# Hybrid encoder trunk, one core: the matmuls in TensorE's waits left out, and the first ones cut to 128 columns

## The chip, the core and the metric
The kernel runs on one core of a Trainium2 chip. The metric is the device time of one execution in microseconds (us); a kernel's time is the median of its runs.

## The reference
What is computed, for 256 tokens of 1024 channels in fp32, in two layers:

```
layer A: h += stick_breaking_attention(rms_norm(h) @ w_qkv) @ w_o     # 16 heads of 64
         h += moe(rms_norm(h))
layer B: k, v = rms_norm(h) @ kv_w  (rope on k);  q = rope(rms_norm(h) @ w_q)
         h += sliding_window_attention_with_sinks(q, k, v) @ w_o       # 16 query heads, 2 of k and v
         h += moe(rms_norm(h))
out = rms_norm(h)

moe(x): 4 groups of 8 experts; each token takes the best group and its best 2 experts there
        y += combine[t, e] * (silu(x @ w_gate[e]) * (x @ w_up[e])) @ w_down[e]   # ff width 512
```

All 32 experts' weights of both layers are read, 6 MB an expert. They are nearly all of the 434 MB that the kernel moves.

## The kernel before
**Weights.** SyncE issues all transfers on one queue. Weights come in slots of 2 MB into a ring of 12 slots in SBUF (`load` and `load_quad`, lines 463 to 501). Ahead of a transfer SyncE waits until GpSimd has counted a slot as free (`free`, line 542, the wait on `freed` in line 494), and GpSimd counts when the matmuls that read the slot have signalled. An expert takes three slots: two with gate and up weights, for half of the contraction each, and one with the down weights. Four experts make a quad of 12 slots; a layer has 8 quads, and each layer's loop runs once over them unless an expert has more than 32 tokens. The last slot of a quad is loaded in two halves (`half_landed`, line 498, then line 499).

**The start.** TensorE waits for a tile that GpSimd has set to zero, runs `WARM_START` matmuls of it on itself into a bank of PSUM that nobody reads (line 1155), and then goes to the value projection (`project_v`, line 1159), whose first weights come in four blocks (`FIRST_BLOCKS`).

**Attention A** (lines 1199 to 1275) runs while SyncE fills the ring up with the first slots of the MoE; GpSimd frees the attention's slots one by one.

**A quad on TensorE** (`quad`, line 1330). `gather` (line 1339) multiplies the rows of the tokens by a selection matrix, so that the tokens of the four experts lie side by side. Then, for each expert e of 0 to 3: at odd e `transpose_shares` (line 1377) transposes the weighted selection matrices of two experts; `gate_up(e, 0)` and `gate_up(e, 1)` (line 1353) multiply by the two gate and up slots, each as soon as its own slot has landed (32 records of 256 columns in four groups of array columns); `combine` (line 1326) adds the expert before to the sums in PSUM; ScalarE (silu) and VectorE (product) form the hidden rows; TensorE transposes them (line 1394), ScalarE copies the result (line 699), and the product with the down weights follows (line 1408). At e = 3 its first half waits for the first half of the last slot, and its second half for the second. After the loop comes `combine` for e = 3.

**The matmuls in question.** `warm(bank, count)` (lines 1132 to 1135) issues `count` matmuls of the identity with 256 columns of parameters into columns 256 to 511 of a bank, which nobody reads. `keep_warm(e, i)` calls it at e = 3 alone, with the counts of `WARM_LAST = (3, 3, 0)`: three ahead of gate_up(3, 0), three between it and gate_up(3, 1), none ahead of the last product. An fp32 matmul stands in the profile as two records, so each batch is six records.

**Behind the quads** of layer A, VectorE and ScalarE copy the sums back into h, TensorE transposes the rows (line 1142) and goes on with attention B (lines 1432 to 1508), while SyncE loads its five slots and then the first of layer B's MoE until the ring is full. Behind those of layer B come the final norm on ScalarE, GpSimd and VectorE, and the store.

Of the kernel before, what the change touches and what calls it, by code (L numbers as in the profile page):

```python
# [28 lines left out]
P = 128  # L29
SEQ, D = 256, 1024  # L30
# [14 lines left out]
QUAD = P // CAP  # L45
# [3 lines left out]
SLOTS_QUAD = 3 * QUAD  # L49
N_A, N_B = 8, 5  # L50

WARM_START = 4

FIRST_BLOCKS = ((0, 1), (1, 2), (2, 4), (4, 8))
WARM_LAST = (3, 3, 0)
EPS = 1e-6
OTHER_GROUP = -1.0e30
FAR = 10000.0
# [121 lines left out]
def build(nc, x, x_t, small_in, w_a, w_moe0, w_b, w_moe1, final_norm, out):  # L180
    w_moe = (w_moe0, w_moe1)
    ctx = ExitStack()
    with ctx:
        def sb(name, shape, dt=F32):
            return ctx.enter_context(nc.sbuf_tensor(name, shape, dt))
# [8 lines left out]
        par = sb("par", [P, N_FIXED])  # L194
# [13 lines left out]
        ps = ctx.enter_context(nc.psum_tensor("ps", [P, 8, 512], F32))  # L208

        ident = par[:, A_ID:A_ID + P]  # L210
# [21 lines left out]
        qT = cut(2 * SEQ).rearrange("p (b q) -> p b q", b=2)  # L232
# [63 lines left out]
        B_GU, B_Y, B_HT, B_SEL = 4, 5, 6, 7  # L296
# [104 lines left out]
        def slot(b):  # L401
            return ring[:, b, :]
# [9 lines left out]
        def wait_m(eng, layer, s, its, lit):  # L412

            b = MOE_AT[layer][s]
            here = 16 * (IN_A[b] + layer * IN_B[b] + MOE_AT[layer][0:s].count(b) + 1)
            if layer == 0:
                eng.wait_ge(landed[b], lit * (16 * PER[0][b]) + here)
            else:
                eng.wait_ge(landed[b], its * (16 * PER[0][b]) + lit * (16 * PER[1][b]) + here)
# [709 lines left out]
        def _(pe):  # L1129
            MM = nc.tensor.matmul  # L1130

            def warm(bank, count):

                for _ in range(count):
                    MM(ps[:, bank, 2 * P:4 * P], ident, par[:, 0:2 * P], start=True, stop=True)  # L1135

            def transpose_rows(n):

                for t in range(T):
                    rows_stand(pe, n, t)  # L1140
                    for k in range(KD):
                        last = nc.tensor.transpose(ps[:, xt_bank(n, t) + k // 4, P * (k % 4):P * (k % 4 + 1)],
                                                   h[:, t, P * k:P * (k + 1)], ident)
                    last.then_inc(xt_psum, 1)
# [7 lines left out]

            pe.wait_ge(zeroed, 1)
            for _ in range(WARM_START):
                MM(ps[:, 7, 0:SEQ], qT[:, 0, 0:P], qT[:, 0, :], start=True, stop=True)
            def project_v(half, k, t):

                wv = slot(A_AT[half]).rearrange("p (k n) -> p k n", k=KD)
                return MM(ps[:, 4 + 2 * half + t, :], xTa[:, k, P * t:P * (t + 1)], wv[:, k, :],  # L1159
                          start=k == 0, stop=k == KD - 1)  # L1160
# [38 lines left out]
            for i in range(PAIRS + 3):  # L1199
                if i < PAIRS:  # L1200
# [4 lines left out]
                    for j, stored in enumerate((qt_stored, kt_stored)):  # L1205
                        if m:
                            pe.wait_ge(stored, m)
                        for k in range(KD):
                            c0 = 256 * j + P * (m % 2)
                            last = MM(ps[:, j, 0:SEQ], w[:, k, c0:c0 + P], xT[:, k, :],  # L1210
                                      start=k == 0, stop=k == KD - 1)
# [38 lines left out]
                if 0 <= i - 3 < PAIRS:  # L1250
# [5 lines left out]
                    for kt in range(2):  # L1256
                        for a in range(2):
# [4 lines left out]
                                      start=kt == 0, stop=kt == 1, skip_group_check=True)  # L1262
# [14 lines left out]
            def moe(layer, before):  # L1277
                transpose_rows(1 + 2 * layer)
                pe.wait_ge(prepared, 1)
                for t in range(T):  # L1280
                    xt_stands(1 + 2 * layer, t)

                    for i in range(KD // 2):
                        for u in range(2):
# [3 lines left out]
                                      stop=i == KD // 2 - 1, skip_group_check=True)  # L1288
# [30 lines left out]
                def combine(it, e):  # L1319

                    pe.wait_ge(selt_done, it * (QUAD // 2) + (e // 2 + 1))
                    pe.wait_ge(y_act, it * QUAD + (e + 2))
                    for t in range(T):
                        for c in range(4):
                            r = slice(CAP * c, CAP * (c + 1))
                            last = MM(acc[:, t, c, :], selT[r, e % 2, t, :], yq[r, :], start=False,  # L1326
                                      stop=False, skip_group_check=True)
                    last.then_inc(summed, 1)

                def quad(g, it, lit):  # L1330

                    pe.wait_ge(selg_done, it + (1 + layer))

                    def gather(ks):
                        for k in ks:
                            if k >= 2:
                                pe.wait_ge(xg_done, it * KD + (k - 1))
                            for t in range(T):
                                last = MM(ps[:, B_XG[k % 2], 0:QUAD * CAP], h[:, t, P * k:P * (k + 1)],  # L1339
                                          selg[:, t, :], start=t == 0, stop=t == T - 1)  # L1340
                            last.then_inc(xg_psum, 1)

                    def gate_up(e, half):

                        s = 3 * e + half
                        wait_m(pe, layer, s, before, lit)
                        w = slot(MOE_AT[layer][s]).rearrange("p (u k f) -> p u k f", u=2, k=4)
                        for k in range(4):
                            kk = 4 * half + k
                            if e == 0:  # L1350
                                pe.wait_ge(xg_done, it * KD + (kk + 1))
                            for j in range(4):
                                last = MM(ps[CAP * j:CAP * (j + 1), B_GU, 0:2 * P].rearrange(  # L1353
                                              "p (u f) -> p u f", u=2),
                                          xg[:, kk, CAP * e:CAP * (e + 1)],
                                          w[:, :, k, P * j:P * (j + 1)],
                                          start=kk == 0, stop=kk == KD - 1, skip_group_check=True)
                        last.then_inc(gu_psum if half else gu_half, 1)

                    def keep_warm(e, i):  # L1360

                        if e == QUAD - 1:
                            warm(B_HT, WARM_LAST[i])


                    gather(range(KD // 2))
                    gate_up(0, 0)
                    gather(range(KD // 2, KD))

                    def transpose_shares(e0):  # L1370

                        pe.wait_ge(selw_done, it + 1)
                        for x in range(2):
                            for t in range(T):
                                at = P * (T * x + t)
                                for c in range(4):
                                    last = MM(ps[CAP * c:CAP * (c + 1), B_SEL, at:at + P],  # L1377
                                              selg[:, t, CAP * (e0 + x):CAP * (e0 + x + 1)], ident,
                                              start=True, stop=True, skip_group_check=True)
                        last.then_inc(selt_psum, 1)  # L1380

                    for e in range(QUAD):
                        b = e % 2
                        if e % 2:
                            transpose_shares(e - 1)
                        if e:
                            keep_warm(e, 0)
                            gate_up(e, 0)
                            keep_warm(e, 1)
                        gate_up(e, 1)  # L1390
                        if e:
                            combine(it, e - 1)
                        pe.wait_ge(hact_done, it * QUAD + (e + 1))
                        nc.tensor.transpose(ps[:, B_HT, 0:P], sil[:, b, :], ident).then_inc(ht_psum, 1)  # L1394
                        pe.wait_ge(ht_done, it * QUAD + (e + 1))

                        pe.wait_ge(y_act, it * QUAD + (e + 1))
                        keep_warm(e, 2)
                        if e == QUAD - 1:
                            pe.wait_ge(half_landed, it * 16 + 16)  # L1400
                        else:
                            wait_m(pe, layer, 3 * e + 2, before, lit)
                        w = slot(MOE_AT[layer][3 * e + 2]).rearrange("p (j n) -> p j n", j=4)
                        for j in range(4):
                            if e == QUAD - 1 and j == 2:
                                wait_m(pe, layer, 3 * e + 2, before, lit)
                            for c in range(4):
                                last = MM(ps[CAP * c:CAP * (c + 1), B_Y, 0:256],  # L1408
                                          hT[:, b, CAP * j:CAP * (j + 1)],
                                          w[:, j, 256 * c:256 * (c + 1)],  # L1410
                                          start=j == 0, stop=j == 3, skip_group_check=True)
                        last.then_inc(y_psum, 1)
                    combine(it, QUAD - 1)
# [78 lines left out]
            for t in range(T):  # L1492
                pe.wait_ge(xkv_act, t + 1)
                pe.wait_ge(xkv_dve, t + 1)
                for k in range(KD):
                    last = MM(ps[:, B_KV, 256 * t:256 * (t + 1)], xTkv[:, k, P * t:P * (t + 1)], w[:, k, :],
                              start=k == 0, stop=k == KD - 1)
# [72 lines left out]
```

## Time and profile before

| | |
|---|---|
| median of 3 runs | 1101.91 us (1101.78 to 1102.35) |
| the profiled execution | 1101.76 us |
| its span, first to last instruction | 1099.8 us |
| TensorE: matmuls busy | 891.9 us (81%), 10034 records |
| TensorE: weight loads busy | 533.5 us (49%) |
| VectorE, ScalarE, GpSimd busy | 142.5, 231.0, 18.0 us |
| mean granted TensorE clock | 0.941 of 2.4 GHz |
| bytes moved | 433.83 MB, mean 394 GB/s over the span |

The profile is of one execution. Its page has a line for each engine with the busy share in 40 equal slices of the span, one for the granted clock of TensorE in tenths of full speed, and two for the transfers. Busy time of TensorE holds overlapping records once. An idle time in brackets names what ended it.

### The profile page before, as it was taken

The page shows a single profiled execution, that of the slowest core. Times are in us where ns is not written, and L with a number is a line of the kernel's source. Part 1 is how long each engine was busy: PE and PEld are TensorE (multiplying, and loading weights), DVE is VectorE, ACT ScalarE, POOL GpSimd, SP SyncE. Part 2 cuts the span into 40 slices and gives each one's busy share as a digit, 9 for nine tenths or more (in the row PEclk, how much of TensorE's full clock was granted, in tenths as well). Part 3 has the DMA queues.
Part 4 walks back from the last instruction along what each step waited for, and adds up shares of the span by engine and source line. Part 5 has one row for each costly group of instructions (what it writes and reads, how often), then busy time and mean ns, then how long its engine had stood idle before and what let it go on. Part 6 is the DMA issues. An engine that isn't in the chain of part 4 may idle for free.

```text
span 1099.8 us, 23560 instructions
## 1 busy us (share of the span) xinstructions
PE 891.9 (81%) x10034; PEld 533.5 (49%) x10034; DVE 142.5 (13%) x446; ACT 231.0 (21%) x555; POOL 18.0 (2%) x40
## 2 busy tenths in 40 slices
PE   9999999987767676868679998998777677676765
PEld 4787465554434343435345646655444444343433
DVE  1333230010000000000013523001000000000001
ACT  1122132230202020202112423223120202020201
POOL 0000000000000000000002000000000000000000
PEclk9999999998899998979899999999888989998979
DMA  9993479999999999999999956999999999999996
GB/s 354 427 395 134 184 270 427 427 428 426 429 427 429 428 427 429 427 428 427 429 425 426 400 229 261 428 428 429 427 428 426 429 427 428 429 428 429 427 428 289
DMA packets 34439, 433.83 MB, mean 394 GB/s; under 512 B 3824, under 2 KB 4336, under 8 KB 6128
## 3 DMA queue, kind: packets, MB, share of 16 engines
q1 hardware_dynamic: 34416, 433.51, 93.8%
q8 instruction: 16, 0.26, 0.1%
q14 instruction: 7, 0.06, 0.0%
HBM read 432.45 MB, written 1.05 MB: 394 GB/s over the span
## 4 chain that ended last, share of the span: by engine, by line
SPq 46%; PE 35%; DMA 13%; issue 2%; ACT 1%; DVE 1%; another core or an unknown queue 0%; ACTq 0%; DVEq 0%; POOLq 0%
SPq L499 41%; DMA ring<-in_w_moe 12%; PE ps L1353 6%; PE ps L1210 5%; PE ps L1194 5%; SPq L498 4%; PE ps L1408 4%; PE ps L1432 2%; PE ps L1326 2%; PE ps L1159 2%; PE ps L1339 2%; PE ps L1135 1%; DMA ring<-in_w_a 1%; PE ps L1377 1%; PE ps L1458 1%
## 5 line engine op out<-in xcount | busy, mean ns | idle before, releaser
L1353 PE MATMUL ps<-ring,xT 128*32 128x256 f32 x4096 | 278.6, 420 | 117.6 <-DMA ring<-in_w_moe 117.6
L1353 PEld LDWEIGHTS ps<-ring,xT 128*32 128x32 f32 x4096 | 132.2, 118 | 241.1 <-DMA ring<-in_w_moe 151.8
L1408 PE MATMUL ps<-ring,hT 128*32 128x256 f32 x2048 | 139.0, 412 | 54.6 <-DMA ring<-in_w_moe 37.4
L1408 PEld LDWEIGHTS ps<-ring,hT 128*32 128x32 f32 x2048 | 65.0, 116 | 107.2 <-issue 33.3
L995 DVE TENSOR_TENSOR sil<-sil,ps 128x128 f32<-128x128 f32 x64 | 18.4, 288 | 625.7 <-ACT sil L696 625.7
L696 ACT ACTIVATE sil<-ps 128x128 f32<-128x128 f32 x64 | 17.7, 277 | 358.4 <-PE ps L1353 358.4
L1326 PE MATMUL ps<-oT 32*128 32x256 f32 x1024 | 77.2, 417 | 8.0 <-ACT oT L701 8.0
L1339 PE MATMUL ps<-oT,h 128*128 128x128 f32 x512 | 74.1, 288 | 1.1 <-DVE oT L970 0.7
L1339 PEld LDWEIGHTS ps<-oT,h 128*128 128x128 f32 x512 | 61.9, 190 | 18.8 <-issue 11.2
L1326 PEld LDWEIGHTS ps<-oT 32*128 32x128 f32 x1024 | 48.6, 194 | 41.7 <-issue 23.9
L701 ACT ACTIVATE oT<-ps 128x256 f32<-128x256 f32 x64 | 24.5, 383 | 177.6 <-PE ps L1408 177.6
L687 ACT ACTIVATE xT<-ps,par 128x128 f32<-128x128 f32 x128 | 47.0, 367 | 61.1 <-PE ps L1339 56.0
L1194 PE MATMUL ps<-ring,oT 128*128 128x512 f32 x128 | 56.9, 596 | 0.0
L1210 PE MATMUL ps<-xT,ring 128*128 128x256 f32 x256 | 56.9, 381 | 0.0
L1210 PEld LDWEIGHTS ps<-xT,ring 128*128 128x128 f32 x256 | 48.1, 190 | 7.7 <-issue 1.5
L1135 PE MATMUL ps<-par 128*128 128x256 f32 x192 | 50.0, 396 | 0.0
L1135 PEld LDWEIGHTS ps<-par 128*128 128x128 f32 x192 | 33.8, 189 | 13.1 <-issue 9.8
L961 DVE TENSOR_TENSOR oT<-par,rank 128x128 f32<-128x128 f32 x68 | 16.7, 287 | 158.7 <-PE ps L1339 158.6
L1194 PEld LDWEIGHTS ps<-ring,oT 128*128 128x128 f32 x128 | 23.6, 190 | 27.4 <-issue 27.4
L1377 PE MATMUL ps<-par,oT 128*32 128x128 f32 x1024 | 36.8, 288 | 0.0
L1377 PEld LDWEIGHTS ps<-par,oT 128*32 128x32 f32 x1024 | 32.5, 118 | 7.1 <-issue 2.9
L699 ACT ACTIVATE hT<-ps 128x128 f32<-128x128 f32 x64 | 17.7, 277 | 65.4 <-PE ps L1394 65.4
(144 smaller groups left out, 510.0 us busy)
## 6 DMA issues: line engine op xcount, KB each, us to landing
ring<-in_w_moe SPq DMA_DIRECT2D x176, 2048.0 KB, 44.9
ring<-in_w_moe SPq DMA_DIRECT2D x32, 1024.0 KB, 46.0
ring<-in_w_a SPq DMA_DIRECT2D x7, 2048.0 KB, 28.8
ring<-in_w_b SPq DMA_DIRECT2D x4, 2048.0 KB, 41.0
ring<-in_w_a SPq DMA_DIRECT2D x1, 1024.0 KB, 9.8
h<-in_x SPq DMA_DIRECT2D x2, 512.0 KB, 15.0
ring<-in_w_b SPq DMA_DIRECT2D x1, 1024.0 KB, 40.9
out<-h SPq DMA_DIRECT2D x4, 256.0 KB, 2.1
```

Of the source, the lines that this page charges most:

```text
L498: sp_.dma_start(slot(b)[:, 0:SLOT // 2], src[:, 0:SLOT // 2]).then_inc(half_landed, 16)
L499: sp_.dma_start(slot(b)[:, r], src[:, r]).then_inc(landed[b], 16)
L687: nc.scalar.activation(xg[:, k, :], ps[:, B_XG[k % 2], 0:QUAD * CAP], ACT.Copy, scale=gain[:, gi, k:k + 1]).then_inc(xg_done, 1)
L701: nc.scalar.activation(yq, ps[:, B_Y, 0:D // 4], ACT.Copy).then_inc(y_act, 1)
L1135: MM(ps[:, bank, 2 * P:4 * P], ident, par[:, 0:2 * P], start=True, stop=True)
L1194: last = MM(ps[:, WO_BANKS[layer][i], :], oT[:, m, P * t:P * (t + 1)], w[:, m, :], start=m == 0, stop=m == KD - 1)
L1210: last = MM(ps[:, j, 0:SEQ], w[:, k, c0:c0 + P], xT[:, k, :], start=k == 0, stop=k == KD - 1)
L1326: last = MM(acc[:, t, c, :], selT[r, e % 2, t, :], yq[r, :], start=False, stop=False, skip_group_check=True)
L1339: last = MM(ps[:, B_XG[k % 2], 0:QUAD * CAP], h[:, t, P * k:P * (k + 1)], selg[:, t, :], start=t == 0, stop=t == T - 1)
L1353: last = MM(ps[CAP * j:CAP * (j + 1), B_GU, 0:2 * P].rearrange("p (u f) -> p u f", u=2), xg[:, kk, CAP * e:CAP * (e + 1)], w[:, :, k, P * ...
L1377: last = MM(ps[CAP * c:CAP * (c + 1), B_SEL, at:at + P], selg[:, t, CAP * (e0 + x):CAP * (e0 + x + 1)], ident, start=True, stop=True, skip ...
L1408: last = MM(ps[CAP * c:CAP * (c + 1), B_Y, 0:256], hT[:, b, CAP * j:CAP * (j + 1)], w[:, j, 256 * c:256 * (c + 1)], start=j == 0, stop=j = ...
```

## The change
`WARM_START` goes from 4 to 8, and these matmuls have 128 columns instead of 256. The function `warm`, the function `keep_warm`, its three calls and `WARM_LAST` go. No wait, no signal, no transfer and no other instruction is touched.

```
-WARM_START = 4
+WARM_START = 8
...
-WARM_LAST = (3, 3, 0)
...
-            def warm(bank, count):
-
-                for _ in range(count):
-                    MM(ps[:, bank, 2 * P:4 * P], ident, par[:, 0:2 * P], start=True, stop=True)
-
...
             pe.wait_ge(zeroed, 1)
             for _ in range(WARM_START):
-                MM(ps[:, 7, 0:SEQ], qT[:, 0, 0:P], qT[:, 0, :], start=True, stop=True)
+                MM(ps[:, 7, 0:P], qT[:, 0, 0:P], qT[:, 0, 0:P], start=True, stop=True)
...
-                    def keep_warm(e, i):
-
-                        if e == QUAD - 1:
-                            warm(B_HT, WARM_LAST[i])
-
-
...
                         if e:
-                            keep_warm(e, 0)
                             gate_up(e, 0)
-                            keep_warm(e, 1)
                         gate_up(e, 1)
...
                         pe.wait_ge(y_act, it * QUAD + (e + 1))
-                        keep_warm(e, 2)
                         if e == QUAD - 1:
```

## Rows read from the trace of the kernel before
**Rows 1.** Page, 40 slices of 27.5 us: granted clock, DMA share, GB/s.
```profile
PEclk9999999998899998979899999999888989998979
DMA  9993479999999999999999956999999999999996
GB/s 354 427 395 134 184 270 427 427 428 426 429 427 429 428 427 429 427 428 427 429 425 426 400 229 261 428 428 429 427 428 426 429 427 428 429 428 429 427 428 289
```
**Rows 2.** Page, costliest groups: the removed matmuls; busy us, mean ns, idle before.
```profile
L1135 PE MATMUL ps<-par 128*128 128x256 f32 x192 | 50.0, 396 | 0.0
```
**Rows 3.** The chain that ended last, by line.
```profile
by line: SPq L499 41.1%; DMA ring<-in_w_moe 12.1%; PE ps L1353 6.1%; PE ps L1210 5.1%; PE ps L1194 5.1%; SPq L498 4.3%; PE ps L1408 3.6%; PE ps L1432 2.5%; issue 2.3%; PE ps L1326 1.9%; PE ps L1159 1.9%; PE ps L1339 1.9%; PE ps L1135 1.4%;
```
**Rows 4.** Windows, 175 and 695 us; last columns granted clock, DMA share, GB/s.
```profile
175.00:180.00 5.00, 5.00 (x90) 3.41 (x86) 0.00 (x0) 0.98 (x2) 0.00 (x0) 1.00 1.00 429
...
695.00:700.00 5.00, 5.00 (x80) 3.31 (x73) 0.00 (x0) 0.98 (x2) 0.00 (x0) 1.00 1.03 442
```
**Rows 5.** Timeline, TensorE, last quad, expert 3: start, duration, what, idle before.
```profile
1079.58 1.93 PE L1353 MATMUL ps<-ring,xT 128*32 128x256 f32 x32 [0.50 <-DMA ring<-in_w_moe]
1081.44 1.56 PE L1135 MATMUL ps<-par 128*128 128x256 f32 x6
1084.47 1.93 PE L1353 MATMUL ps<-ring,xT 128*32 128x256 f32 x32 [1.47 <-DMA ring<-in_w_moe]
...
1088.19 1.07 PE L1408 MATMUL ps<-ring,hT 128*32 128x256 f32 x16 [0.44 <-ACT hT L699]
1089.43 1.07 PE L1408 MATMUL ps<-ring,hT 128*32 128x256 f32 x16 [0.18 <-DMA ring<-in_w_moe]
```
**Rows 6.** Timeline, TensorE, last quad, experts 0 to 2.
```profile
1045.32 3.57 PE L1408 MATMUL ps<-ring,hT 128*32 128x256 f32 x32 [1.91 <-DMA ring<-in_w_moe]
...
1055.10 3.29 PE L1353 MATMUL ps<-ring,xT 128*32 128x256 f32 x32 [2.96 <-DMA ring<-in_w_moe]
...
1060.37 1.93 PE L1408 MATMUL ps<-ring,hT 128*32 128x256 f32 x32 [0.37 <-ACT hT L699]
...
1069.79 3.29 PE L1353 MATMUL ps<-ring,xT 128*32 128x256 f32 x32 [2.04 <-DMA ring<-in_w_moe]
...
1074.78 1.93 PE L1408 MATMUL ps<-ring,hT 128*32 128x256 f32 x32 [0.37 <-ACT hT L699]
```
**Rows 7.** Windows of ten gate_up(1, 1), line 1353: matmul and load busy, clock, DMA.
```profile
301.40:305.60 4.20, 1.93 (x32) 0.94 (x32) 1.00 1.00 425
...
937.30:941.50 4.20, 1.93 (x32) 0.94 (x32) 1.00 1.00 425
...
1054.90:1059.10 4.20, 3.29 (x32) 1.35 (x32) 0.59 1.01 429
sum 42.00, PE 26.95 PEld 11.53; mean PE 2.69 PEld 1.15
```
**Rows 8.** The same of the ten gate_up(1, 0).
```profile
932.40:936.60 4.20, 3.62 (x32) 1.44 (x32) 0.59 0.99 421
...
sum 42.00, PE 23.81 PEld 10.80; mean PE 2.38 PEld 1.08
```
**Rows 9.** Timeline, TensorE, end of the first layer's last quad and the transposes behind.
```profile
566.18 1.93 PE L1353 MATMUL ps<-ring,xT 128*32 128x256 f32 x32 [1.50 <-DMA ring<-in_w_moe]
...
569.82 1.07 PE L1408 MATMUL ps<-ring,hT 128*32 128x256 f32 x16 [0.37 <-ACT hT L699]
571.13 1.07 PE L1408 MATMUL ps<-ring,hT 128*32 128x256 f32 x16 [0.24 <-DMA ring<-in_w_moe]
...
574.66 1.97 PE L1142 MATMUL ps<-par,h 128*128 128x128 f32 x16 [0.82 <-DVE h L1007]
```
**Rows 10.** The start: weight loads of line 1155 (min/median/max ns), then the timeline.
```profile
L1155 PEld LDWEIGHTS ps<-ring x8: 288/332/338, 1.6 to 4.3; 128*128 128x128 f32 x8
...
1.56 3.78 PE L1155 MATMUL ps<-ring 128*128 128x256 f32 x8 [1.56 <-POOL ring L528]
...
14.41 1.10 PE L1159 MATMUL ps<-ring,oT 128*128 128x512 f32 x2 [0.77 <-DMA ring<-in_w_a]
```

## The prediction
> **What bounds the kernel now.** The first view to read is the page's line of slices [rows 1]. The DMA line stands at nine tenths in two long stretches, the eight quads of each MoE layer, where weights arrive at some 427 GB/s and set the pace. It falls in slices 3 to 5 (82 to 165 us, attention of layer A and the way into its MoE) and in slices 23 and 24 (632 to 687 us, attention of layer B): the ring is full and TensorE's own chain sets the time. So a microsecond of TensorE counts in three places only: from the start to the first freed slots of layer A's MoE, from the last transfer of the first MoE layer (571 us) through attention B, and behind the very last transfer (1089.4 us). A delay there passes on whole, because DMA only idles longer.
>
> The removed matmuls are 96 with two records each: 192 records, 50.0 us of busy time [rows 2], twelve in each of 16 quads, and none carries a wait or a signal. The chain that ended last puts 1.4% of the span, 15.4 us, on their line [rows 3]. But it follows the freeing of slots back through TensorE in the first quads of each layer, and the windows there show what that is worth: while these matmuls run at 177 us and at 696 us, DMA is already full (shares 1.00 and 1.03, 429 and 442 GB/s) [rows 4]. A slot freed earlier only waits longer in the DMA queue. So I don't take the chain's 15.4 us.
>
> **The matmuls in the waits.** In the last quad [rows 5] the six records ahead of gate_up(3, 0) are followed by 0.50 us of idleness that a landing ended, the six ahead of gate_up(3, 1), 1.56 us long, by 1.47 us ended the same way. Both batches are over before the weights are there, and the same landings end the waits without them: gain 0.0 us. The first layer's last quad is alike (1.50 us [rows 9]). In earlier quads nothing is to be gained behind a full DMA.
>
> What they give is clock. Without them TensorE idles from the end of gate_up(3, 0) to the landing: 1084.47 - 1079.58 - 1.93 = 2.96 us. The kernel before has that very gap ahead of gate_up(1, 1) in its quads: 2.96 us at 1055.10 [rows 6]. There the burst took 3.29 us where it takes 1.93 in rows 5. Of the ten gate_up(1, 1) in quads that DMA paces [rows 7] (three of the ten stand there, and their sum) four took 1.93 us at a granted clock of 1.00, and six took 2.53 to 3.57 us at 0.59 to 0.67 over their windows, mostly 1.2 GHz instead of 2.4. The sum is 26.95 us, against 19.3 if all were fast. All 16 of gate_up(3, 1) were fast.
>
> Which kind will gate_up(3, 1) be? gate_up(1, 0), one burst earlier, ran slow in four of the ten quads [rows 8] (the slowest, and the sum), behind a long wait ahead of the product before it (1.91 us [rows 6]). Of those four quads one alone had a slow gate_up(1, 1) (rows 8 and rows 7 at 932 and 937 us are such a pair, 3.62 and then 1.93). Of the six with a fast gate_up(1, 0) five had a slow gate_up(1, 1). gate_up(3, 0) comes behind a product and its transposes that had no such wait (1074.78 us, 0.37 us idle before [rows 6]), so I expect it fast, and gate_up(3, 1) slow in about three of four tails.
>
> The price. From the start of gate_up(3, 1) to the start of the product behind it takes 1088.19 - 1084.47 = 3.72 us [rows 5], in the first layer 569.82 - 566.18 = 3.64 us [rows 9]. Where the burst was slow it took 1060.37 - 1055.10 = 5.27 and 1074.78 - 1069.79 = 4.99 us [rows 6]: 1.3 to 1.6 us more, of which I take 1.4. The idleness ahead of the product's second half, which waits for its own landing, hides 0.18 us of it at the end [rows 5] and 0.24 us in the first layer [rows 9]. That leaves 1.2 us for each tail, 2.4 us for both. A tail's lower bound is 0 (the clock stays up). Its upper one has the product slow as well, 3.57 against 1.93 us [rows 6], 1.6 us on top: 2.8 us. I stay at 1.2, since behind both slow bursts of rows 6 the product was at 1.93 again.
>
> Only two tails count. In the other 14 quads a slow gate_up(3, 1) lies under transfers: slots land 4.9 us apart [rows 5], and TensorE idles two to three microseconds ahead of many of them [rows 6]. If that cover were gone, each would cost the same 1.2 us, 17 us in all.
>
> A rule speaks further than the trace here. The Trainium skill (TensorE: Matmul & The Clock Gate, section HAM oscillation) describes matmul bursts between DMA waits of which every one starts at the low clock. By it both tails are slow in every run and the sum is 2.4 us without a chance of less; rows 7 have four fast bursts of ten, and I keep that chance.
>
> **The start.** Four matmuls of 256 columns (eight records, 3.78 us from 1.56 us on) become eight of 128 (sixteen records) [rows 10]. As many columns stream. At full clock 16 records of 128 columns took 1.97 us [rows 9], so some 3.9 us at half clock: 0.1 us more, and I cost it at 0.0, because TensorE waits 0.77 us for the fourth block of the first weights at 14.41 us [rows 10]. Were it bound by weight loads (332 ns each at the low clock [rows 10]), sixteen would take 5.3 us, 1.5 us more, of which 0.77 are covered: 0.8 us as the upper end. The lower end is 0: the products wait for their data.
>
> The skill's same page (section Back-to-back issue gap) says that a stream of weight loads and matmuls is spaced by both, by its figures some 1.45 times the matmul alone at 128 columns; as an estimate, the sum would then be 0.8 us higher. Rows 9 do not bear it out at full clock.
>
> **The sum:** 0.0 (removed, hidden) + 0.0 (start) + 1.2 + 1.2 = +2.4 us on the profiled execution's 1101.76 us (span 1099.8 and 1.96 around it), which is 0.15 us under the median of 1101.91. That gives 1104.16, and against the median 1104.3 us.
>
> **The rivals.**
> One, the side that is not slower: the clock stays up at 1084 us, or at 566 us, or at both. One tail alone costs 1.2 us (1103.1), none gives 1101.9. For it: four of ten in rows 7, and gate_up(3, 0) itself is 1.93 us of work close ahead of the gap. Against it: five of six behind a fast burst. It decides when gate_up(3, 1) takes 1.93 us. Chance 0.22 for one tail, 0.14 for none.
> Two: the low clock lasts into the product in one tail: 2.8 + 1.2 = 4.0 us, 1105.9. For it: the product of 3.57 us in rows 6. Against: both products there that follow a slow burst. Chance 0.10.
> Three: the sixteen records at the start are bound by weight loads, 0.8 us beside the 2.4, 1105.1. Chance 0.02.
> Four: the chain is right and the freed time counts: 15.4 us gained, 2.4 lost, 1088.9. It needs DMA to be short of slots while these matmuls run; rows 4 show it full. Chance 0.04.
>
> **How the numbers follow.** A measurement of this kernel can tell about 0.2%, 2.2 us, from no change. The likeliest case, both tails slow once (0.48), gives +2.4 with some 0.4 either way, so it lies close to that bound; I put 0.40 above it and 0.08 below. Slower: 0.40 + 0.10 + 0.02 = 0.52. Same: 0.08 + 0.22 + 0.14 = 0.44. Faster: 0.04. The range goes from no cost less a run's scatter (1101.6) to rival two with 0.2 us of scatter (1106.1); left out are rival four and a slow product in both tails.
>
> **What the profile after should show.** No row of the removed line. DMA full in both long stretches as before. TensorE's busy time lower by some 50 us less the slower bursts, and a mean granted clock under the 0.94 of before. In each last quad 2.9 to 3.0 us of idleness ahead of gate_up(3, 1), then a burst of over 2.5 us, and a product whose second half waits for nothing. Over the quads that DMA paces, gate_up(3, 1) slow in more than half. Sixteen records in 3.8 to 4.0 us at the start. I am wrong if both tails keep a clock of 1.00, if the time falls (then slots were short), or if the loss sits ahead of 15 us.

## The result and the profile after
The changed kernel takes 1104.78 us (median of 20 runs, 1101.37 to 1107.94), the kernel before 1102.42 us beside it (20 runs, 1101.43 to 1104.68). The ratio is 1.0020 with a 95% interval of 1.0013 to 1.0026: slower by 0.2%. The profiled execution took 1104.48 us, with a span of 1102.4 us. Three much slower executions (1255.90 us in e3, 2306.10 us in e5, 1699.67 us of the kernel before beside e5) stand in no median and no ratio here.

The page of the changed kernel, its head, the slices and the group of gate_up:

```profile
span 1102.4 us, 23192 instructions
PE 856.5 (78%) x9850; PEld 507.9 (46%) x9850; DVE 142.5 (13%) x446; ACT 231.0 (21%) x555; POOL 18.0 (2%) x40
...
PEclk9999999988998888989899999999798989898988
DMA  9993479999999999999999956999999999999996
...
L1347 PE MATMUL ps<-ring,xT 128*32 128x256 f32 x4096 | 292.7, 437 | 158.1 <-DMA ring<-in_w_moe 158.1
```

TensorE has 35 us less of matmuls (856.5 for 891.9: the 50.0 us of [rows 2] are gone, and gate_up alone took 14 back, 292.7 us where the kernel before has 278.6), and the span is 2.6 us longer. The DMA line is the same in 40 slices as in [rows 1]. The granted clock is lower (its mean is 0.927, against 0.941), and waits for weights ahead of gate_up are now 158.1 us where they were 117.6.

The two places where TensorE's time counts, in the timeline of TensorE (start, duration, what, idle before). First layer, last quad, then the last quad of the kernel:

```profile
561.75 1.93 PE L1347 MATMUL ps<-ring,xT 128*32 128x256 f32 x32 [1.98 <-DMA ring<-in_w_moe]
566.65 3.52 PE L1347 MATMUL ps<-ring,xT 128*32 128x256 f32 x32 [2.97 <-DMA ring<-in_w_moe]
...
571.92 1.93 PE L1393 MATMUL ps<-ring,hT 128*32 128x256 f32 x32 [0.36 <-ACT hT L698]
...
1081.15 1.93 PE L1347 MATMUL ps<-ring,xT 128*32 128x256 f32 x32 [1.71 <-DMA ring<-in_w_moe]
1086.05 3.40 PE L1347 MATMUL ps<-ring,xT 128*32 128x256 f32 x32 [2.96 <-DMA ring<-in_w_moe]
...
1091.23 1.93 PE L1393 MATMUL ps<-ring,hT 128*32 128x256 f32 x32 [0.44 <-ACT hT L698]
1093.66 1.15 PE L1320 MATMUL ps<-oT 32*128 32x256 f32 x16 [0.50 <-ACT oT L700]
```

In both, gate_up(3, 0) runs fast, TensorE idles 2.96 or 2.97 us, and gate_up(3, 1) takes 3.52 and 3.40 us where [rows 5, 9] have 1.93. The product behind it is fast again and comes in one piece of 32 records: its second half has its weights already. From the start of gate_up(3, 1) to the start of the product it is 5.27 us (3.64 before) and 5.18 us (3.72 before). The last combine of the kernel before started here:

```profile
1091.01 1.15 PE L1326 MATMUL ps<-oT 32*128 32x256 f32 x16 [0.50 <-ACT oT L701]
```

From the first layer's gate_up(3, 1) to that combine there were 1091.01 - 566.18 = 524.83 us, and now 1093.66 - 566.65 = 527.01, which is 2.18 us more. Nearly all of it is in the tails themselves, from the start of gate_up(3, 1) to that of the combine behind the loop: 574.36 - 566.65 = 7.71 us in the first (6.52 before, 572.70 - 566.18) and 7.61 us in the last (6.54 before), so 1.19 and 1.07 us. The other 0.47 us of this execution came ahead of 566 us; kernels with the old start have their gate_up(3, 1) anywhere from 565.94 (e9_waits_padded) to 566.85 us (e4_ahead_only), so it is taken for an execution's scatter.

The clock itself, in windows of the changed kernel (engine columns left to right PE, PEld, DVE, ACT, POOL; then granted clock, DMA share, GB/s):

```profile
1084.00:1086.00 2.00, 0.00 (x0) 0.00 (x0) 0.00 (x0) 0.00 (x0) 0.00 (x0) 0.92 0.99 414
1086.00:1088.00 2.00, 1.95 (x20) 0.99 (x24) 0.00 (x0) 0.00 (x0) 0.00 (x0) 0.50 1.00 418
1088.00:1090.00 2.00, 2.00 (x28) 1.00 (x24) 0.17 (x1) 0.28 (x1) 0.00 (x0) 0.73 0.99 408
1090.00:1092.00 2.00, 1.56 (x29) 0.80 (x25) 1.01 (x5) 0.28 (x1) 0.00 (x0) 1.00 0.24 96
```

It falls to 1.2 GHz within the idle stretch, before the weights land, and is back at 2.4 GHz when the product starts. And the table that answers to [rows 7], the ten gate_up(3, 1) of the quads that DMA paces (first, third, last and sum):

```profile
331.30:335.50 4.20, 3.57 (x32) 1.38 (x32) 0.59 1.01 425
...
448.90:453.10 4.20, 1.93 (x32) 0.94 (x32) 1.00 1.03 431
...
1086.00:1090.10 4.10, 3.40 (x32) 1.38 (x32) 0.63 0.99 409
sum 41.90, PE 29.89 PEld 12.41; mean PE 2.99 PEld 1.24
```

Eight of the ten were slow, that is, over 2.1 us (ten of all 16); in the kernel before, none of 16.

The start, the sixteen records of 128 columns and the first product:

```profile
1.56 3.78 PE L1149 MATMUL ps<-ring 128*128 128x128 f32 x16 [1.56 <-POOL ring L527]
5.14 1.91 PE L1153 MATMUL ps<-ring,oT 128*128 128x512 f32 x2
```

3.78 us, as for the eight records of 256 columns in [rows 10].

### The profile page after: what moved, and what is told of

Its sections match the earlier page's. It is cut to its first block, busy times and chain, and to the rows that moved or that the text cites. A ratio compares the mean times of both kernels' runs of the same rounds, so it can differ in the third digit from the quotient of the medians.

```text
span 1102.4 us, 23192 instructions
## 1 busy us (share of the span) xinstructions
PE 856.5 (78%) x9850; PEld 507.9 (46%) x9850; DVE 142.5 (13%) x446; ACT 231.0 (21%) x555; POOL 18.0 (2%) x40
## 4 chain that ended last, share of the span: by engine, by line
SPq 38%; PE 34%; DMA 22%; issue 2%; DVE 1%; ACT 1%; another core or an unknown queue 1%; ACTq 0%; DVEq 0%; POOLq 0%
SPq L498 34%; DMA ring<-in_w_moe 21%; PE ps L1347 6%; PE ps L1204 5%; PE ps L1188 5%; PE ps L1393 3%; SPq L497 3%; PE ps L1417 2%; PE ps L1153 2%; PE ps L1333 2%; PE ps L1320 2%; PE ps L1365 1%; DMA ring<-in_w_a 1%; PE ps L1443 1%
## 5 line engine op out<-in xcount | busy, mean ns | idle before, releaser
L1347 PE MATMUL ps<-ring,xT 128*32 128x256 f32 x4096 | 292.7, 437 | 158.1 <-DMA ring<-in_w_moe 158.1
L1347 PEld LDWEIGHTS ps<-ring,xT 128*32 128x32 f32 x4096 | 136.6, 122 | 287.6 <-DMA ring<-in_w_moe 193.2
L1393 PE MATMUL ps<-ring,hT 128*32 128x256 f32 x2048 | 134.1, 405 | 51.6 <-DMA ring<-in_w_moe 35.2
L1320 PE MATMUL ps<-oT 32*128 32x256 f32 x1024 | 80.6, 432 | 8.0 <-ACT oT L700 8.0
L1320 PEld LDWEIGHTS ps<-oT 32*128 32x128 f32 x1024 | 50.9, 205 | 45.3 <-issue 26.9
L1188 PE MATMUL ps<-ring,oT 128*128 128x512 f32 x128 | 56.9, 596 | 0.0
L1153 PE MATMUL ps<-ring,oT 128*128 128x512 f32 x64 | 29.2, 611 | 1.5 <-DMA ring<-in_w_a 1.4
L1380 PE MATMUL ps<-par,sil 128*128 128x128 f32 x64 | 21.3, 332 | 11.5 <-DVE sil L994 11.5
```

The costliest lines, as they stand in the source:

```text
L1188: last = MM(ps[:, WO_BANKS[layer][i], :], oT[:, m, P * t:P * (t + 1)], w[:, m, :], start=m == 0, stop=m == KD - 1)
L1393: last = MM(ps[CAP * c:CAP * (c + 1), B_Y, 0:256], hT[:, b, CAP * j:CAP * (j + 1)], w[:, j, 256 * c:256 * (c + 1)], start=j == 0, stop=j = ...
```

## The experiments
Theory: the loss is the clock, at the two tails, through the gap between gate_up(3, 0) and gate_up(3, 1). Rivals: the start, and TensorE's time in all quads. A third cause, which nobody had named, came out of the first experiment. "Before" is the kernel before, run beside them: 1102.14 us beside e1 to e4, 1102.13 beside e5 to e8, 1102.33 beside e9 to e12. An expected gain or loss is against it.

**e1_waits_only.** The changed kernel with the start of before.
```
-WARM_LAST = (3, 3, 0)
+WARM_LAST = (0, 0, 0)
```


> Only the matmuls in the waits are gone, the start is as before. Theory (clock lost in the two tails): the whole loss is here, +2.4 us against before, 1.2 a tail, and the mean granted clock falls to some 0.925. Rival (the start is what costs): 0 here.

Measured: 1109.72 us, ratio 1.0065 (1.0052 to 1.0078). This is +7.2 us by the ratio, three times what was expected, and 5 us more than the changed kernel, from which it differs at the start alone. The theory as it stood could not say why. Its timeline at the end of the first layer:

```profile
572.61 1.15 PE L1326 MATMUL ps<-oT 32*128 32x256 f32 x16 [0.50 <-ACT oT L701]
...
574.57 0.33 PE L1142 MATMUL ps<-par,h 128*128 128x128 f32 x1 [0.81 <-DVE h L1007]
580.20 3.46 PE L1142 MATMUL ps<-par,h 128*128 128x128 f32 x15 [5.30 <-issue]
583.46 8.04 PE L1496 MATMUL ps<-ring,oT 128*128 128x256 f32 x32
```

One transpose of sixteen, then 5.30 us of idleness that no wait of the program explains ("issue"), then the rest at the low clock, 3.46 us for 15 records where [rows 9] have 1.97 for 16. The first product of attention B (line 1496) is slow in part as well, 8.04 us where the kernel before has 7.14. In this execution both gate_up(3, 1) of the last quads were fast. From the start of the combine to that of this product it took 583.46 - 572.61 = 10.85 us, where the kernel before took 577.03 - 572.70 = 4.33. These 6.5 us and 0.9 us in the attention behind are all of its loss (its span is 7.2 us longer).

**e2_start_only.** The kernel before with the changed start alone.
```
-WARM_START = 4
+WARM_START = 8
...
-                MM(ps[:, 7, 0:SEQ], qT[:, 0, 0:P], qT[:, 0, :], start=True, stop=True)
+                MM(ps[:, 7, 0:P], qT[:, 0, 0:P], qT[:, 0, 0:P], start=True, stop=True)
```


> Only the start is changed, eight matmuls of 128 columns for four of 256. Theory: 0 us, and the sixteen records take 3.8 us. Rival (bound by weight loads at the low clock): 5.3 us for them and up to +0.8 us in all.

Measured: 1102.43 us, ratio 1.0000 (0.9991 to 1.0009). The start costs nothing, and the rival of weight loads falls: 3.78 us for sixteen records.

**e3_between_only** and **e4_ahead_only** tell which batch matters.
```
-WARM_LAST = (3, 3, 0)
+WARM_LAST = (0, 3, 0)      # e3_between_only
+WARM_LAST = (3, 0, 0)      # e4_ahead_only
```


> The three matmuls ahead of gate_up(3, 0) are gone, the three between it and gate_up(3, 1) stay. Theory: the 2.96 us gap ahead of gate_up(3, 1) is what costs, and it stays filled: 0 us against before, both gate_up(3, 1) in the last quads at 1.93 us. Rival (all six are needed, since the clock goes by the work of a longer stretch): +1 to +2.4 us.

> The mirror image: the three ahead of gate_up(3, 0) stay, the three in the gap behind it go. Theory: as with all of them gone, +2.4 us, most gate_up(3, 1) slow. Rival (three of six are enough wherever they stand): 0 to +1 us.

Measured: e3_between_only 1101.84 us, ratio 0.9998 (0.9989 to 1.0007), and all sixteen gate_up(3, 1) of its profile at 1.93 us. e4_ahead_only 1103.21 us, ratio 1.0010 (1.0000 to 1.0020), ten of its sixteen slow, among them both of the tails:

```profile
1086.61 3.30 PE L1353 MATMUL ps<-ring,xT 128*32 128x256 f32 x32 [2.97 <-DMA ring<-in_w_moe]
...
1091.68 1.93 PE L1408 MATMUL ps<-ring,hT 128*32 128x256 f32 x32 [0.44 <-ACT hT L699]
```

So the place counts: the three in the gap do all of the work, the three ahead of gate_up(3, 0) none that can be measured. e4's loss is half of what I expected, and its interval ends at +2.2 us, just short of the +2.4.

**e5_long_between.** The gap more than filled.
```
-WARM_LAST = (3, 3, 0)
+WARM_LAST = (3, 12, 0)
```


> Twelve matmuls in place of three between gate_up(3, 0) and gate_up(3, 1), 24 records of some 0.21 us, 5.1 us in a gap of 3.0: gate_up(3, 1) starts about 2 us after its weights in all 16 quads. Theory (TensorE's time counts in the two tails alone, and the slack there is 0.2 to 0.4 us): +3 to +3.6 us. Rival (late slots hold up the transfers in every quad, as the chain view suggests): 16 times 2 us, +30 us.

Measured: 1106.87 us, ratio 1.0044 (1.0030 to 1.0057), +4.8 us by the ratio, more than the 3.0 to 3.6 us expected.

```profile
562.66 1.93 PE L1353 MATMUL ps<-ring,xT 128*32 128x256 f32 x32
564.53 5.45 PE L1135 MATMUL ps<-par 128*128 128x256 f32 x24
569.90 1.93 PE L1353 MATMUL ps<-ring,xT 128*32 128x256 f32 x32
```

gate_up(3, 1) starts 7.24 us after gate_up(3, 0), where slots land 4.9 us apart: 2.3 us late, 2.1 us when 0.2 of slack is taken off, 4.2 us for two tails. That lies within the interval (3.3 to 6.3 us); I had taken gate_up(3, 1) to start 2.0 us late, 0.3 too little. In the profiled execution (1108.20 us) 1.4 us more came ahead of gate_up(3, 0) of the first layer's last quad (562.66 us, 561.25 in the kernel before). e7_no_start, whose gaps are filled as before, shows 562.56 there, so that may be scatter. Late in all sixteen quads, it costs about what two of them explain, and not the 30 us of the rival.

**e6_each_expert.** The gaps of experts 1 and 2 filled too.
```
-                        if e == QUAD - 1:
+                        if e:
                             warm(B_HT, WARM_LAST[i])
```


> The same six records in both gaps of experts 1 and 2 as well as of expert 3. Theory: the clock stays up in nearly all of the quads (mean granted clock 0.97 or more) and the time stays the same, 0 us, since a slow burst there lies under the transfers. Rival (slow bursts in the middle quads also cost): up to 2 us gained.

Measured: 1102.19 us, ratio 0.9998 (0.9989 to 1.0007), mean granted clock 0.988. A wide window over the second layer's DMA-paced quads, first of the kernel before:

```profile
760.00:1090.00 330.00, 243.69 (x3203) 137.49 (x3195) 17.28 (x72) 56.00 (x131) 0.00 (x0) 0.90 1.00 426
```

and the same window of e6_each_expert:

```profile
760.00:1090.00 330.00, 266.86 (x3496) 164.18 (x3496) 18.62 (x78) 62.21 (x143) 0.00 (x0) 0.98 1.00 426
```

The clock goes from 0.90 to 0.98, and the transfers move at 426 GB/s in both. A slow burst in the middle quads costs nothing that can be measured, as the prediction had it.

**e7_no_start.** No matmuls ahead of the first product.
```
-WARM_START = 4
+WARM_START = 0
```


> No matmuls ahead of the first product at all. Theory (the start is covered by the first transfers, with 0.8 us of idleness ahead of the fourth block): 0 to +1 us, the first products run at the low clock for longer. Rival (the start is bound by data alone): 0; rival (the early clock matters): +1.5 to +3 us.

Measured: 1102.12 us, ratio 1.0000 (0.9991 to 1.0009). The start's matmuls bring nothing that can be measured, in either form.

**e8_one_between.** One matmul in the gap, none ahead.
```
-WARM_LAST = (3, 3, 0)
+WARM_LAST = (0, 1, 0)
```


> One matmul (two records, 0.43 us) in the gap behind gate_up(3, 0), none ahead of it: the gap is 2.5 us of idleness. Theory: the clock falls less often than with none, so +1 to +2.2 us, with some gate_up(3, 1) slow among the 16. Rival (any work in the gap keeps the clock): 0 us and all 16 fast.

Measured: 1111.32 us, ratio 1.0084 (1.0070 to 1.0097), a miss like e1. TensorE stands still behind the first MoE loop here as well, and ahead of the first transpose:

```profile
573.80 1.15 PE L1326 MATMUL ps<-oT 32*128 32x256 f32 x16 [0.50 <-ACT oT L701]
581.36 3.66 PE L1142 MATMUL ps<-par,h 128*128 128x128 f32 x16 [6.41 <-issue]
```

Of the 6.41 us some 0.8 are the wait for VectorE that the others have there too, which leaves 5.6. Seven of the sixteen gate_up(3, 1) were slow, the first layer's last among them.

**A second cause: instructions.** e1 and e8 have the standstill, while e3, e4, e7 and the changed kernel don't. What sets the first two apart is neither start nor clock, but how much shorter TensorE's program is ahead of that place (a matmul is two records, and the loop's body counts once). e3 and e4 leave out 6 records, e7 leaves out 8, e8 10 and e1 12; the changed kernel leaves out 12 and adds 8. The view of the DMA queues has the fetches of instructions as a queue of its own. In the window 176 to 200 us, the first quad of layer A, with TensorE inside the loop, the kernel before:

```profile
q1 hardware_dynamic: 706, 10.27, 100.3%
q8 instruction: 1, 0.02, 0.3%
```

e1_waits_only, the same window:

```profile
q1 hardware_dynamic: 708, 10.29, 100.4%
```

and e1_waits_only in the window 584 to 592 us, where the kernel before has no packet of that queue:

```profile
q1 hardware_dynamic: 229, 3.33, 100.0%
q8 instruction: 1, 0.02, 0.9%
```

One fetch less in the first pass of the loop, and one more behind the loop. The one more, at 588.3 us, can't be what TensorE waited for, since it comes 8 us after TensorE went on (580.20 us). Within the standstill there is one of these packets, at 577.8 us; the kernel before has one at 577.7 us too, while its TensorE works. Three runs test whether the number of instructions counts.

**e9_waits_padded.** e1 with four matmuls of 32 columns more at the start (8 records), so as many instructions as the changed kernel.
```
-WARM_LAST = (3, 3, 0)
+WARM_LAST = (0, 0, 0)
...
                 MM(ps[:, 7, 0:SEQ], qT[:, 0, 0:P], qT[:, 0, :], start=True, stop=True)
+                MM(ps[:, 7, 0:32], qT[:, 0, 0:P], qT[:, 0, 0:32], start=True, stop=True)
```


> The matmuls in the waits are gone and the start has its four matmuls of 256 columns, as in e1_waits_only, and four more of 32 columns: as many instructions on TensorE as in the changed kernel. Theory (e1's further 5 us is a wait for instructions behind the first MoE loop, which depends on how many instructions stand ahead of it): no idleness of 5 us at 575 us, +1.2 to +2.6 us against before. Rival (the changed kernel's eight matmuls of 128 columns do something for the clock or the start that e1 lacks): +7 us as in e1.

Measured: 1103.37 us, ratio 1.0011 (1.0002 to 1.0021). Four tiny matmuls at the start take some 6 us off the time. The same place as in e1:

```profile
573.36 1.15 PE L1327 MATMUL ps<-oT 32*128 32x256 f32 x16 [0.50 <-ACT oT L701]
575.32 1.97 PE L1142 MATMUL ps<-par,h 128*128 128x128 f32 x16 [0.81 <-DVE h L1007]
577.69 7.14 PE L1497 MATMUL ps<-ring,oT 128*128 128x256 f32 x32 [0.41 <-ACT oT L634]
```

**e10_after_four.** The changed kernel with four matmuls at the start.
```
-WARM_START = 8
+WARM_START = 4
```


> The changed kernel with four instead of eight matmuls of 128 columns at the start: as many instructions as e1_waits_only. Theory (instructions): TensorE idles some 5 us without a wait right behind the first MoE loop, +6.5 to +8.5 us. Rival (the start's shape): as the changed kernel, +2.4 us.

Measured: 1110.10 us, ratio 1.0064 (1.0050 to 1.0078).

```profile
575.84 0.33 PE L1136 MATMUL ps<-par,h 128*128 128x128 f32 x1 [0.81 <-DVE h L1006]
581.45 3.46 PE L1136 MATMUL ps<-par,h 128*128 128x128 f32 x15 [5.29 <-issue]
```

The shape of the start doesn't matter (e7 shows that none is needed), its number of instructions does.

**e11_short_clock_kept.** The standstill without the clock's fall: e3 and e7, which cost nothing each, together.
```
-WARM_START = 4
+WARM_START = 0
...
-WARM_LAST = (3, 3, 0)
+WARM_LAST = (0, 3, 0)
```


> No matmuls at the start, and of those in the waits only the three between gate_up(3, 0) and gate_up(3, 1): each alone cost nothing (e7_no_start, e3_between_only), together they shorten TensorE's program by more than e1 does. Theory (instructions): some 5 us of idleness at 575 us, +5 to +6 us, with both gate_up(3, 1) of the last quads at 1.93 us. Rival (what e1 lost was clock): 0 us.

Measured: 1108.57 us, ratio 1.0051 (1.0037 to 1.0065), with all sixteen gate_up(3, 1) fast.

```profile
566.39 1.93 PE L1353 MATMUL ps<-ring,xT 128*32 128x256 f32 x32 [1.46 <-DMA ring<-in_w_moe]
...
574.90 0.55 PE L1142 MATMUL ps<-par,h 128*128 128x128 f32 x3 [0.81 <-DVE h L1007]
580.53 2.98 PE L1142 MATMUL ps<-par,h 128*128 128x128 f32 x13 [5.09 <-issue]
```

The two causes are apart: this one costs 5.6 us by the ratio, for 5.1 of idleness and transposes that follow at the low clock.

**e12_one_padded.** e8 with the same four small matmuls at the start.
```
-WARM_LAST = (3, 3, 0)
+WARM_LAST = (0, 1, 0)
...
                 MM(ps[:, 7, 0:SEQ], qT[:, 0, 0:P], qT[:, 0, :], start=True, stop=True)
+                MM(ps[:, 7, 0:32], qT[:, 0, 0:P], qT[:, 0, 0:32], start=True, stop=True)
```


> One matmul in the gap behind gate_up(3, 0), as in e8_one_between, and four more of 32 columns at the start. Theory: the 6 us of idleness at 575 us are gone, and what is left is the clock with one matmul in place of none: +0.5 to +2.2 us. Rival (e8's 9 us had to do with the one matmul): +9 us.

Measured: 1103.66 us, ratio 1.0007 (0.9998 to 1.0016); no standstill, seven of sixteen gate_up(3, 1) slow. One matmul in the gap is not enough to keep the clock. Whether it helps at all against none (e9, 1.0002 to 1.0021) these runs don't tell.

## Why the prediction was right
It was right in sign and mechanism, and in size: +2.4 us forecast, +2.36 us between the medians, +2.2 by the ratio. That the size fits so closely is in part luck: two terms were off and made up for each other, the loss changes from run to run, and a second loss stayed away by the number of instructions (below).

- **Hidden work, 0.0 us.** Right. e3 leaves out half of it and gains nothing, and e5 puts 5.45 us in all sixteen quads and pays for about two. The chain's 15.4 us [rows 3] were no gain: the changed kernel has none of that line and is no faster, and DMA was full where the line ran [rows 4]. Its gate_up(3, 1) of layer A's second quad starts 6.1 us earlier (215.9 us for 222.0), and one quad later that lead is gone (272.5 for 272.1).
- **The tails.** Right. Both tails of the profiled execution have the gap of 2.96 us and a slow burst, and cost 1.19 and 1.07 us, 1.2 forecast. Two terms were off and made up for each other: the 1.4 us from burst to product was 1.63 and 1.46, and what the product's second half hides was not 0.24 and 0.18 but 0.44 and 0.39 us, since the product in one piece (1.93 us) is also shorter than in two of 1.07.
- **How often.** Three of four were forecast. Five traces have the gap open and empty (the changed kernel, e1, e4, e9, e10): 36 of their 50 gate_up(3, 1) under full DMA were slow, but only 6 of their 10 tails (four of five in the first layer, two of five at the end). That a fast burst ahead makes a slow one likelier held in the 13 traces that leave gate_up(1, 0) and gate_up(1, 1) as they were (all but e6): behind a fast gate_up(1, 0) 63 of 82 were slow, behind a slow one 20 of 48.
- **An even loss was not to be had.** Whether a tail is slow changes from run to run. The changed kernel's runs go from 1101.4 us, where the fastest of before is too, to 1107.9; e4 and e9, which open the same gap, came out at some +1.1 us each, as if one tail were slow. Their intervals and that of the changed kernel overlap, so the size of the loss is known only as some 0.1 to 0.25%.
- **The product slow as well** (2.8 us for a tail) isn't in the profile; the runs above 1106.4 us may be of that kind, but they have no trace.
- **The start, 0.0 us.** Right: e2 and e7 measure none. The rule of the Trainium skill (TensorE: Matmul & The Clock Gate, section Back-to-back issue gap), by which the prediction put the sum 0.8 us higher, did not show: 3.78 us for both forms. Worked out again (1.45 times 3.78 us, less 3.78 and the 0.77 us covered), that estimate is 0.9 us.
- **What the prediction had no word for** is the loss of some 6 to 8 us (5.6 by the ratio in e11) that hangs on the number of TensorE's instructions. It gave no chance to it. That the changed kernel is spared is owed to the start's four extra matmuls, which made up for eight of the twelve records taken out of the loop (e10: without them, 1110.10 us, outside the range). Here the prediction was lucky; nothing in the views I read would have told so.

## What to carry to other kernels
Useless matmuls in a wait pay for themselves only where the burst behind the wait is on the path, and only if they stand in the gap itself and fill enough of it (here three did, one did not). Look for the few places where the engine's time counts (here the last burst of each layer), and fill the gap right ahead of them; the rest of a DMA-paced loop may run at the low clock for free.

When an edit changes how many instructions an engine has, a change of some microseconds may come from that number and not from what the edit was made for. Before a result is put down to the edit, look for idleness by "issue" behind a loop's end, and run the edit once more padded to its old length.

## What was not expected of the hardware
TensorE stood still for 5.1 to 5.6 us at the end of the first MoE loop in e1, e8, e10 and e11, with no semaphore to wait for, while weights went on arriving at some 420 GB/s. Leaving out 8 records or fewer did no harm, 10 or more did, and 12 or 10 with 8 put back did not. Two things in the traces go with it.

- The place of the stop moves with the count. Of the sixteen records of the transposes (line 1142 or 1136), e8, which leaves out 10 records, issues none before the stop; e1 and e10, which leave out 12, issue one; e11, which leaves out 14, issues three. Two records less ahead (14 left out for 12) let two more through.
- One packet of the instruction queue (16 KB: 16 packets are 0.26 MB on the page of the kernel before) comes at 180 to 186 us, in the loop's first pass, in the ten kernels that don't stop, and is missing there in the four that do. Those four have a packet within the stop (577.8, 578.6, 578.8 and 577.9 us in e1, e8, e10 and e11), and TensorE goes on 2.4 to 2.8 us after it.

This fits a block of instructions that begins at a fixed count: where it begins inside the loop, it is fetched in the first pass, and where it begins behind the loop, only on the way out. That is argued and not shown. No row names an engine for a packet, the other kernels have a packet at 577 to 581 us too without a stop, and no kernel stops at the end of the second loop.

During the standstill the clock falls to its low level (0.50 in e1 from 576 to 584 us), so the next transposes take 3.46 us for 15 records. The idleness of 5 us is thus paid for twice.
